# Turning the attention keys two heads at a time, with the rotated part written by SBUF transfers, GpSimd's work in quarters, and a new instruction order

### What does this kernel compute?

```python
kv = (rms_norm(c_kv, kv_a_norm_g) @ w_kv_b).reshape(B, L, MLA_HEADS, QK_NOPE_DIM + V_HEAD_DIM)
k_nope, v = kv[..., :QK_NOPE_DIM], kv[..., QK_NOPE_DIM:]
k_nope = rms_norm(k_nope, k_norm_g[:QK_NOPE_DIM])
k_rope = rms_norm(k_rope_raw, k_norm_g[QK_NOPE_DIM:])     # one for all heads
k_rope = apply_rope(k_rope, cos, sin)
s = (einsum('bqhd,bkhd->bhqk', qn, k_nope) + einsum('bqhr,bkr->bhqk', qr, k_rope)) * scale
p = softmax(where(mask, s, -inf)) ; o = einsum('bhqk,bkhd->bqhd', p, v)
h = h + concatenate([y_pool, o]) @ w_out
g = rms_norm(h, ffn_norm_g)
h = h + (silu(g @ w_gate) * (g @ w_up)) @ w_down
```

### Which lines change?

Four things. The normalized keys are turned in pairs of heads: four transposes of 128 columns a tile into one bank, two banks in turn by tile, evicted in two pieces of 64 rows (even and odd heads). The rotated part is added once on GpSimd, turned once for all tiles by three transposes, split into high and low, and written into rows 64 to 95 of `kT` of all heads by 18 transfers from SBUF to SBUF on SyncE's queue, ahead of the loads of the output weights. GpSimd's gaining and splitting of weight tiles is done in four quarters each. And on TensorE, VectorE, ScalarE and GpSimd the calls stand in a new order, written out one by one; some helper functions are cut finer and have waits of their own for it.

```diff
@@ SyncE
-            for n in range(T_POOL, N_TILES):
+            for n in range(T_POOL, T_OUT):
+                load_w(n)
+            sp.wait_ge(krT_hi_ready, 2)
+            sp.wait_ge(krT_lo_ready, 2)
+            for t in range(NT + 1):
+                for turned, keys_out in ((krT_hi, kT_hi), (krT_lo, kT_lo)):
+                    sp.dma_start(keys_out[NOPE:HD, :, keys_of(t)].bitcast(F32),
+                                 turned[rope_rows(t), None, P * (t // 4):P * (t // 4) + rows_of(t)].bitcast(F32)
+                                 .to_broadcast([ROPE, HEADS, rows_of(t)])).then_inc(ropes_landed, 16)
+            for n in range(T_OUT, N_TILES):
                 load_w(n)
@@ GpSimd
-            def key_rope(t):
-                n = rows_of(t)
-                if t >= 2:
-                    pool.wait_ge(kT_done, t - 1)
-                pool.tensor_tensor(ks[t % 2][0:n, :, NOPE:HD],
-                                   kra[0:n, t:t + 1, :].to_broadcast([n, HEADS, ROPE]),
-                                   krb[0:n, t:t + 1, :].to_broadcast([n, HEADS, ROPE]), ALU.add)\
-                    .then_inc(ks_rope_ready, 1)
+                pool.tensor_tensor(kra[:, :, :], kra[:, :, :], krb[:, :, :], ALU.add).then_inc(key_ropes_ready, 1)
...
+            def split_lo(n, part, parts=4):
+                s, w = raw_slot(n), SIZES[n] // parts
+                c = slice(w * part, w * (part + 1))
+                if part == 0:
+                    pool.wait_ge(w_hi_ready, n + 1)
+                last = pool.tensor_tensor(w_lo[s][:, c], w_raw[s][:, c], w_hi[hi_slot(n)][:, c].bitcast(F32),
+                                          ALU.subtract)
@@ ScalarE
             def kT_high(t):
                 n = rows_of(t)
                 a.wait_ge(kT_done, t + 1)
-                a.activation(kT_hi[0:HD, :, keys_of(t)],
-                             psf[0:HD, 5 * 512:7 * 512].rearrange("p (h c) -> p h c", h=HEADS)[:, :, 0:n],
-                             ACT.Copy).then_inc(kT_hi_ready, 1)
+                for odd in range(2):
+                    a.activation(by_parity(kT_hi, odd)[:, :, keys_of(t)],
+                                 ps[NOPE * odd:NOPE * (odd + 1), kT_bank(t), :].rearrange("p (h c) -> p h c", c=P)
+                                 [:, :, 0:n], ACT.Copy).then_inc(kT_hi_ready, 1)
+            def ropes_high():
+                a.wait_ge(krT_done, 1)
+                for rows, c in ROPE_PARTS:
+                    a.activation(krT_hi[rows, c], ps[rows, 7, c], ACT.Copy).then_inc(krT_hi_ready, 1)
...
             values(7)
-            a.activation(r2[:, :], ss[:, 0:1], ACT.Exp, scale=0.0)
-            values(8)
+            split_hi(T_OUT, half=0)
+            split_hi(T_OUT, half=1)
+            split_hi(T_OUT + 1, half=0)
             exponentials(0)
+            values(8)
@@ VectorE
             def kT_low(t):
                 n = rows_of(t)
-                d.wait_ge(kT_hi_ready, t + 1)
-                d.tensor_tensor(kT_lo[0:HD, :, keys_of(t)],
-                                psf[0:HD, 5 * 512:7 * 512].rearrange("p (h c) -> p h c", h=HEADS)[:, :, 0:n],
-                                kT_hi[0:HD, :, keys_of(t)].bitcast(F32), ALU.subtract).then_inc(kT_lo_ready, 1)
+                for odd in range(2):
+                    d.wait_ge(kT_hi_ready, 2 * t + 2)
+                    d.tensor_tensor(by_parity(kT_lo, odd)[:, :, keys_of(t)],
+                                    ps[NOPE * odd:NOPE * (odd + 1), kT_bank(t), :]
+                                    .rearrange("p (h c) -> p h c", c=P)[:, :, 0:n],
+                                    by_parity(kT_hi, odd)[:, :, keys_of(t)].bitcast(F32), ALU.subtract)\
+                        .then_inc(kT_lo_ready, 1)
@@ TensorE
             def key_turn(t):
                 pe.wait_ge(ks_nope_ready, t + 1)
-                pe.wait_ge(ks_rope_ready, t + 1)
-                if t >= 1:
-                    pe.wait_ge(kT_lo_ready, t)
-                for h in range(HEADS):
-                    c = 5 * 512 + P * h
-                    last = pe.transpose(psf[0:HD, c:c + n], ks[t % 2][0:n, h, :], ident[0:n, 0:n])
+                if t >= 2:
+                    pe.wait_ge(kT_lo_ready, 2 * t - 2)
+                for p in range(HEADS // 2):
+                    last = pe.transpose(ps[:, kT_bank(t), P * p:P * p + n],
+                                        ks[t % 2][0:n, 2 * p:2 * p + 2, :].rearrange("p h c -> p (h c)"),
+                                        ident[0:n, 0:n])
                 last.then_inc(kT_done, 1)
+            def ropes_turn():
+                pe.wait_ge(key_ropes_ready, 1)
+                for g, tiles in enumerate(ROPE_TURNS):
+                    n, w = rows_of(tiles[-1]), ROPE * len(tiles)
+                    last = pe.transpose(ps[0:w, 7, P * g:P * g + n],
+                                        kra[0:n, tiles[0]:tiles[-1] + 1, :].rearrange("p t c -> p (t c)"),
+                                        ident[0:n, 0:n])
+                last.then_inc(krT_done, 1)
...
             def score(h, part):
+                if h == 0 and part == 0:
...
+                    pe.wait_ge(kT_lo_ready, 2 * NT + 2)
+                    pe.wait_ge(ropes_landed, 16 * 2 * (NT + 1))
```

More of the change, by code:

```diff
@@ L190, in v_bank, with rope_rows @@
     return 4 - t % 2 if t < NT else 6
+ROPE_TURNS = [range(0, 4), range(4, 8), range(8, NT + 1)]
+ROPE_PARTS = [(slice(0, P), slice(0, 2 * P)), (slice(0, ROPE), slice(2 * P, 2 * P + META + FILL))]
+def rope_rows(t):
+    first = ROPE * (t % 4)
+    return slice(first, first + ROPE)
 A0, B0, R0, QN0, QR0 = 0, 9, 18, 27, 35
@@ L312, in build @@
         x_rows.append(at("x_rows2", [P, D], cursor[0]))
-        ks = [take(f"ks{i}", [P, HEADS, HD]) for i in range(2)]
+        ks = [take(f"ks{i}", [P, HEADS, NOPE]) for i in range(2)]
+        krT_hi = take("krT_hi", [P, len(ROPE_TURNS) * P], F32R)
         sq = take("sq", [P, HEADS * NOPE])
@@ L785, in split_w_kv, with split_w_kvb @@
                         .then_inc(w_kv_hi_ready, 1)
[L787 to L792, removed]
+            def split_w_kvb(i, k):
+                part, landed = ((w_k, w_k_landed), (w_v, w_v_landed))[i]
+                a.wait_ge(landed, 16)
+                a.activation(part[0][:, k, :], part[2][:, k, :], ACT.Copy,
+                             scale=cols[:, C_KV + k:C_KV + k + 1]).then_inc(w_kvb_hi_ready, 1)
             def take_z(t):
@@ L1044, in g_high, with square_h2 @@
                              scale=cols[:, C_FFN + k:C_FFN + k + 1]).then_inc(g_hi_ready, 1)
-            for half in range(2):
-                for k in range(4 * half, 4 * half + 4):
-                    g_high(k)
+            def square_h2(half):
+                a.wait_ge(h2_ready, half + 1)
                 if half == 1:
@@ new lines, in _ @@
+            split_x_half(1, 0)
+            split_w_kv(2)
+            split_x_half(0, 1)
+            split_w_kv(3)
+            split_x_half(1, 1)
+            split_x(2, 0)
+            take_z(0)
+            split_x(3, 0)
+            take_z(1)
+            split_x(4, 0)
+            split_x(4, 1)
+            take_z(2)
+            split_hi(T_Q)
+            split_hi(T_Q + 1)
+            take_z(3)
+            split_x(5, 0)
+            split_x(5, 1)
+            split_x(5, 2)
+            split_w_kvb(0, 0)
@@ new lines, in _ @@
+            take_z(4)
+            split_w_kvb(0, 1)
+            zT_high(0)
+            zT_high(1)
+            split_w_kvb(1, 0)
+            split_w_kvb(1, 1)
+            square_own()
+            take_z(5)
+            square_rows(0)
+            take_zq()
+            square_rows(1)
+            square_rows(2)
+            take_z(6)
+            zT_high(2)
+            zqT_high()
+            split_hi(T_QB)
+            square_rows(3)
+            split_hi(T_QB + 1)
+            take_z(7)
@@ new lines, in _ @@
+            square_rows(4)
+            take_z(8)
+            zT_high(3)
+            square_rows(6)
+            zT_high(4)
+            take_queries(0)
+            take_queries(1)
+            factor_roots()
+            query_squares()
+            key_squares(0)
+            key_squares(1)
+            query_roots()
+            key_root(0)
+            values(0)
+            split_hi(T_POOL, block=0)
+            key_root(1)
+            key_squares(2)
+            values(1)
+            split_hi(T_POOL, block=1)
@@ new lines, in _ @@
+            ropes_high()
+            key_squares(3)
+            split_hi(T_POOL, block=2)
+            key_root(2)
+            kT_high(0)
+            key_root(3)
+            key_squares(4)
+            values(2)
+            split_hi(T_POOL, block=3)
+            qT_high(0)
+            kT_high(1)
+            split_hi(T_POOL + 1)
+            values(3)
+            key_root(4)
+            qT_high(1)
+            key_squares(5)
+            split_hi(T_MIX)
+            kT_high(2)
+            key_root(5)
@@ new lines, in _ @@
+            key_squares(6)
+            kT_high(3)
```

(410 more changed lines are left out.)

842 lines of the change are left out of this document (359 added, 483 removed).

### Where does the old version spend its time?

The page is one execution under the profiler, slowest core; times in us unless marked ns, Lnnn a source line. Parts: engine busy times, 40 slices in busy tenths (PEclk is TensorE's granted clock), DMA queues, the critical chain, the costliest instruction groups (busy, mean ns, idle before and its releaser), DMA issues.

```text
span 243.6 us, 3559 instructions; the slowest of 8 cores (242.5 to 243.6 us)
## 1 busy us (share of the span) xinstructions
PE 227.6 (93%) x1305; PEld 195.1 (80%) x1305; DVE 195.9 (80%) x295; ACT 169.0 (69%) x235; POOL 62.2 (26%) x63
## 2 busy tenths in 40 slices
PE   6789997999989988999999999899999999999994
PEld 6679997898767886789988878688888888888982
DVE  3576995787999977878995789699969969979782
ACT  4666859956885444689996696979739568586630
POOL 1000034028977575006555771000000000000000
PEclk9999999999999999999999999999999999999999
DMA  6999999929100008289309599999999999999602
GB/s 144 268 326 335 275 335 310 301 59 303 46 0 0 4 1 225 122 253 315 125 5 320 194 262 311 331 318 331 344 340 339 331 328 340 338 343 323 253 0 86
DMA packets 10721, 55.93 MB, mean 230 GB/s; under 512 B 1440, under 2 KB 1696, under 8 KB 5456
## 3 DMA queue, kind: packets, MB, share of 16 engines
q1 hardware_dynamic: 10672, 55.67, 70.7%
q0 software_dynamic: 32, 0.03, 0.1%
HBM read 55.18 MB, written 0.52 MB: 229 GB/s over the span
## 4 chain that ended last, share of the span: by engine, by line
PE 63%; DMA 10%; DVE 10%; SPq 7%; ACT 5%; issue 3%; ACTq 0%
PE ps L1511 16%; PE ps L1513 15%; PE ps L1512 15%; DMA x_own<-in_x_own 7%; DVE w_lo L1113 3%; DMA w_raw<-in_w 3%; PE ps L1804 3%; PE ps L1814 3%; PE ps L1672 2%; PE ps L1707 2%; SPq L553 2%; DVE kT_lo L1297 2%; PE ps L1785 1%; SPq L577 1%; PE ps L1782 1%
## 5 line engine op out<-in xcount | busy, mean ns | idle before, releaser
L1113 DVE TENSOR_TENSOR w_lo<-w_raw,w_hi 128x2048 fp32r<-128x2048 f32 x32 | 73.3, 2326 | 7.9 <-ACT w_hi L761 7.9
L761 ACT ACTIVATE w_hi<-w_raw 128x2048 fp32r<-128x2048 f32 (+2 forms) x43 | 72.5, 1723 | 4.4 <-DMA w_raw<-in_w 4.4
L1511 PE MATMUL ps<-w_hi,gT_hi 128*128 128x512 f32 (+1 forms) x96 | 36.6, 381 | 1.4 <-DVE w_lo L1113 0.8
L694 POOL TENSOR_TENSOR w_lo<-w_raw,w_hi 128x2048 fp32r<-128x2048 f32 (+1 forms) x7 | 29.9, 4274 | 27.8 <-ACT w_hi L761 27.8
L1513 PE MATMUL ps<-w_hi,gT_lo 128*128 128x512 f32 (+1 forms) x96 | 35.9, 374 | 0.0
L1512 PE MATMUL ps<-w_lo,gT_hi 128*128 128x512 f32 (+1 forms) x96 | 35.8, 373 | 0.0
L1511 PEld LDWEIGHTS ps<-w_hi,gT_hi 128*128 128x128 f32 x96 | 18.1, 188 | 5.2 <-DVE w_lo L1113 1.3
L1513 PEld LDWEIGHTS ps<-w_hi,gT_lo 128*128 128x128 f32 x96 | 18.1, 188 | 3.4
L1512 PEld LDWEIGHTS ps<-w_lo,gT_hi 128*128 128x128 f32 x96 | 18.1, 189 | 3.1
L1511 PE MATMUL ps<-w_kv_hi,x_hi 128*128 128x288 f32 (+1 forms) x64 | 19.3, 302 | 0.7 <-DVE x_lo L1151 0.4
L1512 PE MATMUL ps<-w_kv_lo,x_hi 128*128 128x288 f32 (+1 forms) x64 | 18.9, 295 | 0.0
(11 more groups left out here) (217 smaller groups left out, 551.5 us busy)
## 6 DMA issues: line engine op xcount, KB each, us to landing
w_raw<-in_w SPq DMA_DIRECT2D x39, 1024.0 KB, 15.1
x_rows<-in_x_rows SPq DMA_DIRECT2D x7, 512.0 KB, 7.7
w_raw<-in_w SPq DMA_DIRECT2D x3, 768.0 KB, 14.6
w_kv_raw<-in_w_kv SPq DMA_DIRECT2D x4, 288.0 KB, 6.1
x_raw<-in_x SPq DMA_DIRECT2D x1, 1104.0 KB, 19.5
x_raw<-in_x SPq DMA_DIRECT2D x2, 512.0 KB, 10.2
x_raw<-in_x SPq DMA_DIRECT2D x1, 1024.0 KB, 13.4
x_raw<-in_x SPq DMA_DIRECT2D x2, 288.0 KB, 6.2
```

The source lines that it names most:

```text
L694: pool.tensor_tensor(w_lo[s][:, 0:w], w_raw[s][:, 0:w], w_hi[hi_slot(n)][:, 0:w].bitcast(F32), ALU.subtract).then_inc(w_lo_on_pool, 1)
L761: last = a.activation(w_hi[hi_slot(n)][:, c], w_raw[s][:, c], ACT.Copy, scale=gain)
L1113: last = d.tensor_tensor(w_lo[s][:, 0:w], w_raw[s][:, 0:w], w_h[:, 0:w].bitcast(F32), ALU.subtract)
L1511: pe.matmul(out, l_h, r_h, start=first, stop=False)
```

### What were the times without the change?

| | |
|---|---|
| time, median of 3 runs | 246.2 us (245.82 to 246.38) |
| profiled execution: time, span of slowest core | 245.33 us, 243.6 us |
| granted TensorE clock of the cores | 0.997 to 1.0 |
| TensorE busy | 227.6 us (93%), 1305 matmuls |
| VectorE busy | 195.9 us (80%), 295 |
| ScalarE busy | 169.0 us (69%), 235 |
| GpSimd busy | 62.2 us (26%), 63 |
| DMA | 55.93 MB, mean 230 GB/s |
| chain that ended last | TensorE 63%, DMA 10%, VectorE 10%, SyncE's queue 7%, ScalarE 5% |

### What was expected?

From about 62 to 100 us TensorE and VectorE were taken as nearly full. Terms -4.3 + 1.6 - 1.0 = -3.7, with 0.9 taken back, gave -2.8 us: 243.4 us, range 240.4 to 247.0.

### Faster or slower?

The kernel now needs 1.5% less time.

The kernel after takes 242.8 us, median of 5 runs, beside 246.0 us before in the same rounds; over the undisturbed runs the ratio is 0.9854, with a 95% interval of 0.9827 to 0.9881, that is 242.4 us. The profiled execution took 241.89 us, its slowest core 240.1 us, its fastest 237.0. Before, the cores lay between 242.5 and 243.6.

The account below looks back on a forecast made before the run.

Parts of the forecast that it names:

- "Nothing" for the new orders, plus or minus 1 us: Orders elsewhere: they move work on engines that wait for each other little, so no gain was priced, plus or minus 1 us.
- 36 fewer transposes, 4.3 us of TensorE net: Key tiles: four transposes instead of eight over nine tiles save 4.7 us, less 0.4 for turning the rotated part.
- Added VectorE time, 1.6 us: Key evictions in two half-width pieces: 0.1 us more each tile, plus 0.7 us for the rotated part's low half.
- Waits of about 1 us dropped with the second bank: Key turns: two alternating banks drop each turn's wait for the tile before, a gain of about 1 us.
- 0.9 us taken back for ScalarE's three weight pieces ahead of the first exponential: ScalarE has three weight pieces before the first exponential, so 0.9 us of the gain was taken back.
- The strongest way to slower, the 18 transfers ahead of the output weights: Rotated part's transfers, 1.9 us each in series from 70 us, land last at 104; near 250 us; slower overall 0.23.
- The feed forward part "starts earlier and takes as long as before": After the front: TensorE has no idle time from 160 to 200 us, so the end should gain what the front gains.
- Quarters "off the path": GpSimd's operations in quarters cost start-up, but off the path; no time was priced for them.

Follow-up runs that it names:

- the first four runs: Kernel after with: transposes issued twice, 255.9 us; old order and whole GpSimd operations, 257.7; whole GpSimd operations only, 253.8; old order from output projection's end, 254.6. Kernel before: 257.4.

### Why the prediction came out near, and where it was wrong

The forecast was 243.4 us (240.4 to 247.0); measured were 242.4 by the ratio. The direction and the size are right, the reasons only in part. That the sum came near is partly luck: the terms that it priced came to a gain of 2.8 us, where the new turning and the quarters without the new order measured a loss of 1.2 (245.9 times 0.0048), and the order, put at nothing, brought 4.8.

**Main cause.** As it is laid, the gain needs both halves of the change, the new turning and the new order. With the new key turning and GpSimd's quarters but the old order, the kernel took 247.3 us beside 245.9 before, ratio 1.0048 (1.0026 to 1.0070), while the whole change had 0.9855 (0.9810 to 0.9899) on the same chip: the order is worth 4.8 us once the new turning is there. On the middle core, with 1.3 us of pooling products, which the new order moves from ahead of the first score to behind it, set on the same side, it shortens the keys by 3.0 us, the heads by 1.4 and the start of the feed forward part by 1.8; of the last, 0.7 is what the quarters cost in the old order (19.03 us with them, 18.3 with whole operations). With the old turning in the new order the kernel took 271.3 us, as each turn then waits for the eviction of the tile before, 19.6 us in all on the slowest core. The turning makes room and frees the order; the order uses it. Whether an order laid for the old turning could have gained by itself was not tried.

**"Nothing" for the new orders, plus or minus 1 us: the step that failed.** The forecast put nothing on the new orders, as the engines that they move work on wait for each other little, and it had no term for the order within the key stage. In the stage from first key product to first score before, TensorE was idle 3.5 us of 46.9 and VectorE 7.2; with the new turning and the quarters in the old order TensorE's idle time grew to 6.5 us (47.17 less 40.66 busy), and nothing was won. In the kernel after VectorE is busy 39.2 us of 42.2, 93% instead of 85%. The new order also moves the weight splits and the mean square at the start of the feed forward part: with the old order restored from the output projection's end, 0.8 us came back between first score and first activation turn.

**36 fewer transposes, 4.3 us of TensorE net: too large, and not all on the path.** The term took 1.05 us for eight from the chain, where the record of the last one runs on while the next product has begun. Start to start, eight held TensorE 0.79 us (58.64 to 59.43) and four 0.36, and turning the rotated part 0.43: net 3.2. With the four transposes of a tile issued twice the stage grew by 1.3 to 2.2 us for 3.4 us more of TensorE, so about half of such time counts, at least when it is put back in the new order.

**Added VectorE time, 1.6 us: borne out.** A full tile's low eviction took 1.215 us before and takes two times 0.683 after, 0.15 more for each of eight tiles, and the rotated part's low half 0.57: 1.8 us. How much of it the stage paid was not tried by itself; VectorE is the fullest engine there.

**Waits of about 1 us dropped with the second bank: the wait left, the time did not.** With the old order the 1.9 us for the previous eviction are gone, and 2.3 us for the normalized keys and 2.0 for the pooling sums are there instead.

**0.9 us taken back for ScalarE's three weight pieces ahead of the first exponential: not seen.** TensorE's wait for the exponentials is 0.5 us after, 0.6 before.

**The strongest way to slower, the 18 transfers ahead of the output weights: did not happen.** They were issued every 0.66 us from 65.0 to 76.3 us on the slowest core, overlapped, landed 2.5 to 3.8 us after issue, so by about 80 us, 15 us ahead of the first score at 95.15. The output weights were issued from 87.4 us, when SyncE's queue had waited 10.4 us for buffers that the pooling product reads. The forecast's 1.9 us for each, one after another, missed that they overlap.

**The feed forward part "starts earlier and takes as long as before": true for most cores, not for the slowest.** Its start became 1.1 us shorter on all cores. On the slowest core the rest became 1.2 us longer, 78.5 instead of 77.3 us from the first activation turn to the last product, as a late weight tile landed at 223.15 us, 21.93 after its issue, and TensorE waited behind its splits. In a second run of the same kernel the slowest core again took 78.5.

**Quarters "off the path": not quite.** A VectorE operation between two SBUF operands can stand still until GpSimd's running operation ends. Two lines of the kernel before show it on VectorE, with GpSimd's operations beside them:

```profile
137.72 2.57 DVE L1427 TENSOR_TENSOR ya_lo<-o,ya_hi 128x128 fp32r<-128x128 f32 x1 [0.38 <-ACT ya_hi L1019]
...
145.56 3.55 DVE L1113 TENSOR_TENSOR w_lo<-w_raw,w_hi 128x2048 fp32r<-128x2048 f32 x1
...
135.51 4.63 POOL L694 TENSOR_TENSOR w_lo<-w_raw,w_hi 128x2048 fp32r<-128x2048 f32 x1 [4.25 <-ACT w_hi L761]
141.37 5.60 POOL L694 TENSOR_TENSOR w_lo<-w_raw,w_hi 128x2048 fp32r<-128x2048 f32 x1 [1.23 <-ACT w_hi L761]
```

The first takes 0.28 us in its three other places and ends here at 140.29, just behind GpSimd's end at 140.14; the second takes 2.28 alone. After, the split at 142.75 takes 2.28, since GpSimd, fed earlier by ScalarE, was done at 141.83:

```profile
142.75 2.28 DVE L1257 TENSOR_TENSOR w_lo<-w_raw,w_hi 128x2048 fp32r<-128x2048 f32 x1
...
136.28 5.55 POOL L712 TENSOR_TENSOR w_lo<-w_raw,w_hi 128x512 fp32r<-128x512 f32 x4 [9.08 <-ACT w_hi L803]
```

The Trainium skill, "GPSIMD Engine Reference", section "Key points", says that GpSimd shares its SBUF interfaces with VectorE, with contention for VectorE instructions that have two SBUF inputs; this trace agrees, 2.57 us for an operation of 0.28. By that rule the evictions from PSUM with one SBUF operand should be spared, and the trace agrees there too: `kT_lo` took 1.39 to 1.41 us for the two pieces of a tile whether GpSimd ran beside it or not.

**What stays open.** Whether the quarters pay: whole operations in the kernel after made the key stage 0.8 to 1.4 us shorter on three cores and 1.9 us longer on a fourth, made no difference to the start of the feed forward part, and no time at full clock was taken of them. And why the slowest core's first key product comes 1.3 us later than before's slowest: on it ScalarE waited up to 1.9 us at a time for weights to land, on another core 0.5; the order of the front was not tried by itself. Nor was it tried why the late weight tiles come late on some cores and not on others.

### What carries over to other kernels?

Where two engines alternate in a stage and both are about 85% busy or more, as here, time taken from one can become waits for the other until the order is laid anew; judge the two changes together, and price an order by the idle time of both engines, not by the waits of one. An order that lets evictions trail needs the banks for it. Time gained ahead of a stream of loads that keeps the DMA engines full can come back as waits for its last pieces, so read the end of the slowest core too. Before putting a long two-operand operation on GpSimd, look at which VectorE operations with two SBUF inputs can meet it: the loss is the rest of the GpSimd operation, and whether they meet may differ from core to core.

### What did the hardware show?

- The stall between VectorE and GpSimd goes by whole operations: 5.09 us for 0.74 beside one of 4.54, with quarters at most 1.82 (0.74 alone). It works the other way too: four quarters of GpSimd beside VectorE's splits took 8.31 us, without them 5.03. In the profiled run of the kernel after one such meeting went either way: on four cores VectorE's split took 1.76 to 1.78 us, on the other four it took 0.74 and the GpSimd quarter beside it took 2.3 us instead of 1.3.
- The same program on neighbouring cores fell on either side of such a meeting: the new turning with old order and whole operations had key stages of 46.8 and 53.2 us on two cores that were at full clock up to it.
- 18 transfers from SBUF to SBUF with rows of 512 bytes kept the DMA engines fully busy for little more than half the rate of the weight loads with their 8 KB rows. Their window in the kernel after, which stands against 338 GB/s from 160 to 200 us above:

```profile
67.00:77.00 10.00, 9.37 (x53) 7.63 (x52) 9.87 (x17) 8.65 (x15) 5.87 (x5) 1.00 1.01 189
```

The Trainium skill, "DMA: Bandwidth & Descriptors", section "Specifications", gives 512 bytes as the least transfer for the full line rate; here, between SBUF places, with the source read eight times over and 32 partitions written, 512 bytes reached 189 GB/s with the engines busy throughout, and for this pattern the measurement decides. No run parts the length of the rows from the rest of the pattern.
- TensorE's granted clock was 0.80 in the ten microseconds in which TensorE waited 5.6 us and was busy 4.36, where a core without that wait had 1.00, and 0.83 over a stage with 19.6 us of waits. On the chip of the first four runs it was also 0.86 to 0.92 from 160 to 200 us on cores 4 to 7, where TensorE was busy throughout, so a lower clock did not go with gaps alone.
